# Attention of the first block: values taken unit by unit, the division moved behind them, the rotation in a bank of its own

**Trace summary.** The page is one execution under the profiler, slowest core; times in us unless marked ns, Lnnn a source line. Parts: engine busy times, 40 slices in busy tenths (PEclk is TensorE's granted clock), DMA queues, the critical chain, the costliest instruction groups (busy, mean ns, idle before and its releaser), DMA issues. The chain is left out here.

```text
span 4122.8 us, 51895 instructions
## 1 busy us (share of the span) xinstructions
PE 3922.3 (95%) x21121; PEld 2408.7 (58%) x21121; DVE 1655.6 (40%) x3076; ACT 856.8 (21%) x1680; POOL 679.8 (16%) x504
## 2 busy tenths in 40 slices
PE   7998899999999999899999999989999998999988
PEld 4565545555448666588845767767656545443333
DVE  2345343224764564443374656543234314111111
ACT  3224320000121333210103333331123201100000
POOL 0002212222420111033242423220002200000000
PEclk9999999999999999999999999999999998999999
DMA  5107611112541110164253011012400416999999
GB/s 179 41 1 283 221 41 62 62 62 97 173 129 57 47 31 26 62 243 170 91 183 70 27 32 29 22 33 103 126 1 1 164 44 251 406 421 422 422 421 373
DMA packets 323236, 580.09 MB, mean 141 GB/s; under 512 B 58829, under 2 KB 189229, under 8 KB 322361
## 3 DMA queue, kind: packets, MB, share of 16 engines
q1 hardware_dynamic: 323000, 576.77, 38.2%
HBM read 566.08 MB, written 10.63 MB: 140 GB/s over the span
## 5 line engine op out<-in xcount | busy, mean ns | idle before, releaser
L3440 PE MATMUL dn_ps<-room,dn_w 128*128 128x512 f32 (+1 forms) x616 | 230.9, 521 | 0.5 <-DVE dn_v_tok L3990 0.3
L972 PE MATMUL ffn_up_ps<-room 128*128 128x384 f32 (+1 forms) x704 | 203.9, 432 | 0.0
L972 PE MATMUL ffn_up_ps<-ffn_up_t,room 128*128 128x384 f32 (+1 forms) x704 | 196.7, 432 | 0.0
L5006 PE MATMUL experts_ps<-experts_ring,experts_xs 128*64 128x512 f32 (+1 forms) x768 | 162.4, 573 | 23.7 <-DMA experts_ring<-in_w_up 23.7
L2728 PE MATMUL hgrn_ps<-room,hgrn_w 128*128 128x512 f32 x372 | 170.4, 593 | 1.4 <-DVE hgrn_v L2983 0.9
L5006 PE MATMUL experts_ps<-experts_ring,room 128*64 128x512 f32 (+1 forms) x768 | 160.8, 569 | 9.9 <-DMA experts_ring<-in_w_up 9.4
L972 PEld LDWEIGHTS ffn_up_ps<-room 128*128 128x128 f32 x704 | 133.8, 190 | 55.7
L972 PEld LDWEIGHTS ffn_up_ps<-ffn_up_t,room 128*128 128x128 f32 x704 | 133.8, 190 | 55.7
L1058 DVE TENSOR_TENSOR room<-ffn_up_ps,room 128x384 f32<-128x384 f32 (+1 forms) x154 | 73.4, 489 | 222.2 <-PE ffn_up_ps L972 220.7
L5100 DVE TENSOR_TENSOR x_sb<-x_sb,experts_ps 128x512 f32<-128x512 f32 x56 | 38.5, 688 | 299.0 <-PE experts_ps L4941 299.0
L3440 PEld LDWEIGHTS dn_ps<-room,dn_w 128*128 128x128 f32 x616 | 113.1, 192 | 76.5 <-issue 67.0
(11 more groups left out here) (707 smaller groups left out, 7317.9 us busy)
## 6 DMA issues: line engine op xcount, KB each, us to landing
experts_ring<-in_w_gate SPq DMA_DIRECT2D x128, 704.0 KB, 15.3
experts_ring<-in_w_up SPq DMA_DIRECT2D x128, 704.0 KB, 16.9
experts_ring<-in_w_down SPq DMA_DIRECT2D x160, 512.0 KB, 14.1
att_wm<-in_mod_w SPq DMA_DIRECT2D x20, 2048.0 KB, 9.3
ffn_w<-in_ffn_w_down SPq DMA_DIRECT2D x37, 1024.0 KB, 4.9
ffn_up_wm<-in_ada_w SPq DMA_DIRECT2D x12, 2048.0 KB, 12.5
ffn_w<-in_ffn_w_up SPq DMA_DIRECT2D x22, 1024.0 KB, 7.6
ffn_front<-in_ffn_w_down SPq DMA_DIRECT2D x18, 1024.0 KB, 4.9
```

The source lines that it names most:

```text
L972: mm = nc.tensor.matmul(result(n, p), lhs[:, k, :], rhs[:, k, :], start=k == 0, stop=k == half - 1)
L3440: mm = nc.tensor.matmul(out, ahead.tile[:, k, :] if k < by_ahead else wt[:, h % 2, piece, k, :], hT[:, k, tok], start=k == 0, stop=k == KD ...
L5006: mm = nc.tensor.matmul(ps[out_rows, 3 * n + c, 0:b - a], xs_now[:, j, at:at + SLOTS], ring[:, w_at + a:w_at + b], start=j == 0, stop=j == ...
```

**Starting point.**

| what | value |
|---|---|
| median of 3 runs | 4128.84 us |
| profiled execution | 4124.59 us |
| its span | 4122.8 us |
| TensorE busy over the span | 3922.3 us (95%) |
| stretch of the attention, 340 to 376 us (first pair of heads) | TensorE busy 31.94 of 36.00, VectorE 19.15, ScalarE 17.71, GpSimd 10.58; granted clock 0.97 |
| 376 to 413 us (second pair) | TensorE busy 31.11 of 37.00, VectorE 20.92, ScalarE 19.89, GpSimd 13.92; granted clock 0.95 |
| 413 to 450 us (third pair) | TensorE busy 30.86 of 37.00, VectorE 21.36, ScalarE 18.65, GpSimd 13.73; granted clock 0.95 |
| 450 to 490 us (fourth pair) | TensorE busy 32.24 of 40.00, VectorE 14.03, ScalarE 18.36, GpSimd 12.69; granted clock 1.00 |

**Reference program.**

```python
def _softmax_attend(q, k, v):
    s = jnp.einsum('bhgqd,bhkd->bhgqk', q, k, preferred_element_type=jnp.float32) * (ATT_HEAD_DIM ** -0.5)
    p = jax.nn.softmax(s, axis=-1).astype(v.dtype)
    return jnp.einsum('bhgqk,bhkd->bhgqd', p, v)
...
    o_blocks = lax.map(lambda qb: _softmax_attend(qb, k_all, va), q_blocks)
...
    b_ctx = _softmax_attend(qa[:, :, :, :n_ctx], ka[:, :, :n_ctx], va[:, :, :n_ctx])
```

**Change tried.** The exponents are no longer divided. They are turned as they are, and after each unit the turned exponents become the stationary operand (128 keys by 128 queries) past which 64 columns of `av` stream, so that the result lies tokens by features. VectorE multiplies it by the reciprocal sums on its way out of PSUM (`leave`), TensorE turns it back (`turn_back`), and VectorE copies it home (`home`). The products of a unit are taken in the next unit, and the turn back in the one after. The rotation's matmul goes to bank 2, one of the banks of the scores. The modulation keeps bank 7 in columns of its own; its blocks move from positions 0, 1, 3, 4 of each pair (0 to 4 of the last, one more before the loop) to positions 0 to 4 of the first three pairs and 0 to 2 of the last. GpSimd has no work left in the loop, and ScalarE no store.

```diff
+            def values(u):
+                n_keys = keys_of(units[u][1])
+                taken(u)
+                for a in (1, 0):
+                    for kt in range(n_keys):
+                        mm = nc.tensor.matmul(ps[:, OTHER, a * DH:(a + 1) * DH], pT[:, u % 2, (1 - a) * n_keys + kt, :], av[:, kt, a * DH:(a + 1) * DH], start=kt == 0, stop=kt == n_keys - 1)
                 mm.then_inc(S["pv_done"], 1)
+
+            def turn_back(u, bank=OTHER):
+                pe.wait_ge(S["o_done"], u + 1)
+                nc.tensor.transpose(ps[:, bank, P:2 * P], o_tok[:, u % 2, :], ident).then_inc(S["o_turned"], 1)
...
             def other_free(u):
...
+                pe.wait_ge(S["mod_out"], mods_through(u - 1))
+                if u >= 2:
+                    pe.wait_ge(S["o_done"], u - 1)
+                if u >= 3:
+                    pe.wait_ge(S["stored"], u - 2)
...
                 if m == 0:
-                    pe.wait_ge(S["b_normed"], u + 1)
-                if m == 1 or t < CTX_TILES:
-                    pe.wait_ge(S["normed"], u + 1)
+                    pe.wait_ge(S["exp_done"], 2 * u + (1 if t >= CTX_TILES else 2))
+                if m == 1:
+                    pe.wait_ge(S["exp_done"], 2 * u + 2)
...
-                    nc.tensor.matmul(ps[:, OTHER, :], swap[:, :], raw[:, j + 1, CTX:], start=True, stop=True).then_inc(S["swapped"], 1)
+                    nc.tensor.matmul(ps[:, SWAP, :], swap[:, :], raw[:, j + 1, CTX:], start=True, stop=True).then_inc(S["swapped"], 1)
...
-                if at == LAT_UNITS:
-                    taken(u - 1)
-                    values(j, True)
...
-                if at == TILES - 1:
-                    taken(u)
-                    values(j, False)
...
+                else:
+                    other_free(u)
+                if u:
+                    values(u - 1)
+                if u >= 2:
+                    turn_back(u - 2)
+                if u in mod_of:
+                    modulate(mod_of[u], OTHER)
...
-                pool.wait_ge(S["inverted"], u + 1)
-                a = 0
-                flat = probs[:, u % 2, a, 0:keys_of(t) * P]
-                nc.gpsimd.tensor_scalar(flat, flat, st[:, u % 2, 3, a:a + 1], None, ALU.mult).then_inc(S["normed"], 1)
...
+            def leave(u):
+
+                if u >= 2:
+                    dve.wait_ge(S["o_turned"], u - 1)
+                if u in mod_of:
+                    dve.wait_ge(S["mod_mm"], mod_of[u] + 1)
+                if u >= 1:
+                    n = u - 1
+                    dve.wait_ge(S["pv_done"], n + 1)
+                    dve.wait_ge(S["inverted"], n + 1)
+                    nc.vector.tensor_tensor(o_tok[:, n % 2, :].rearrange("p (a f) -> p a f", a=2), ps[:, OTHER, 0:P].rearrange("p (a f) -> p a f", a=2),
+                                            inv[:, n % 4, :].unsqueeze(2).broadcast_to([P, 2, DH]), ALU.mult).then_inc(S["o_done"], 1)
+                if u >= 2:
+                    home(u - 2)
+                if u in mod_of:
+                    modulated(mod_of[u], OTHER)
+
+            def home(n, bank=OTHER):
+                j, t = units[n]
+                dve.wait_ge(S["o_turned"], n + 1)
+                nc.vector.tensor_copy(oT[:, j, t * P:(t + 1) * P], ps[:, bank, P:2 * P]).then_inc(S["stored"], 1)
...
-                nc.vector.reciprocal(s[:, 3, :], s[:, 2, :]).then_inc(S["inverted"], 1)
-                dve.wait_ge(S["inverted"], u + 1)
-                flat = probs[:, u % 2, 1, 0:keys_of(t) * P]
-                nc.vector.tensor_scalar(flat, flat, s[:, 3, 1:2], None, ALU.mult).then_inc(S["b_normed"], 1)
...
+                nc.vector.reciprocal(inv[:, u % 4, :], st[:, u % 2, 2, :]).then_inc(S["inverted"], 1)
+                if u:
+                    leave(u - 1)
```

More of the change, by code:

```diff
@@ L2051, in even_attention, with mods_through @@
     LAT_UNITS = TILES - CTX_TILES
-    OPENING, LOOP = 3, 4
     OPENING_BANKS = (7, 6)
-    TURN, OTHER = 6, 7
-    def mod_at(j):
-        return (0, 1, 3, 4) if j + 1 < PAIRS else (0, 1, 2, 3, 4)
+    TURN, OTHER, SWAP = 6, 7, 2
+    MOD_AT = {TURN: slice(0, MOD_PART), OTHER: slice(2 * P, 2 * P + MOD_PART)}
+    mod_of = {}
+    for u in range(len(units)):
+        if u % TILES < (5 if u < 3 * TILES else 3):
+            mod_of[u] = len(OPENING_BANKS) + len(mod_of)
+    def mods_through(u):
+        return len(OPENING_BANKS) + sum(x <= u for x in mod_of)
     jobs, jobs_through = [], {}
@@ L2084, in even_attention @@
         probs = sb("probs", 2, 2, N)
-        pT = sb("pT", 2 * TILES, LAT)
-        pTc = sb("pTc", 2 * CTX_TILES, CTX)
+        pT = sb("pT", 2, 2 * TILES, P)
+        o_tok = sb("o_tok", 2, P)
+        inv = sb("inv", 4, 2)
         sn = sb("scan_gain", 1)
@@ L2090, in even_attention @@
         n_mod = len(chunks)
-        assert n_mod == OPENING + sum(len(mod_at(j)) for j in range(PAIRS))
+        assert n_mod == len(OPENING_BANKS) + len(mod_of)
         wm = sb("wm", 2, KD, 512)
@@ L2095, in even_attention @@
         block, S = stack.enter_context(phase(nc, tag, "gain_in", "rope_in", "sel_in", "scan_gain_in", "marks_set", "ot_set", "squares", "ss_mm", "q_rows", "q_turned", "mean_done", "root_done", "rs_done", "rk_turned", "rk_copied", "rk_mm",
-                                             "k_scaled", "gained", "swapped", "roped", "scores", "max_done", "exp_done", "normed", "b_normed", "turned",
-                                             "taken", "pv_done", "stored", "inverted", "rotated", "top_done",
+                                             "k_scaled", "gained", "swapped", "roped", "scores", "max_done", "exp_done", "turned",
+                                             "taken", "pv_done", "o_done", "o_turned", "stored", "inverted", "rotated", "top_done",
                                              "scan_sq", "scan_sq_act", "scan_sum", "scan_mean", "scan_root", "scan_r", "scan_scaled", "scan_done", "scan_turned", "scan_taken", "mod_in*2", "bias_in", "mod_mm", "mod_out", "mod_stored", "x_in", "half_bank"))
@@ L2169, in modulate @@
                 pe.wait_ge(S["mod_in"][m % 2], 16 * (m // 2 + 1))
-                if m >= len(OPENING_BANKS):
-                    pe.wait_ge(S["mod_out"], m)
                 for k in range(KD):
                     for g in range(MOD_GROUPS):
-                        mm = nc.tensor.matmul(ps[MOD_ROWS[g], bank, 0:MOD_PART], mod.sc[:, mod.row:mod.row + 2, k], wm[:, m % 2, k, g * MOD_PART:(g + 1) * MOD_PART],
+                        mm = nc.tensor.matmul(ps[MOD_ROWS[g], bank, MOD_AT[bank]], mod.sc[:, mod.row:mod.row + 2, k], wm[:, m % 2, k, g * MOD_PART:(g + 1) * MOD_PART],
                                               start=k == 0, stop=k == KD - 1)
@@ L2286, in _ @@
             qk(0)
+            qk(1)
             modulate(1, OPENING_BANKS[1])
-            qk(1)
-            modulate(len(OPENING_BANKS), OTHER)
             for u, (j, t) in enumerate(units):
@@ L2297, in _ @@
                         qk(u + 2)
-                if t >= CTX_TILES:
-                    pe.wait_ge(S["taken"], jobs_of[u][1] + 1)
                 if at == 2 and j + 1 < PAIRS:
                     pe.wait_ge(S["gained"], j + 2)
-                    pe.wait_ge(S["mod_out"], OPENING + LOOP * j + 2)
-                    nc.tensor.matmul(ps[:, OTHER, :], swap[:, :], raw[:, j + 1, CTX:], start=True, stop=True).then_inc(S["swapped"], 1)
+                    nc.tensor.matmul(ps[:, SWAP, :], swap[:, :], raw[:, j + 1, CTX:], start=True, stop=True).then_inc(S["swapped"], 1)
                 if at in (1, 3) and j < TILES // 2:
@@ L2306, in _ @@
                     turn_scan(2 * j + at // 2)
[L2307 to L2310, removed]
-                if at == LAT_UNITS:
-                    taken(u - 1)
-                    values(j, True)
[L2314 to L2317, removed]
-                if at == TILES - 1:
-                    taken(u)
-                    values(j, False)
-            keep_busy(nc, ps[:, TURN, :].rearrange("p (a n) -> p a n", a=4), ident, ident.unsqueeze(1).broadcast_to([P, 4, P]), 4)
+                if t >= CTX_TILES:
+                    pe.wait_ge(S["taken"], jobs_of[u][1] + 1)
+                else:
[6 more added lines that the diff above has]
+                    modulate(mod_of[u], OTHER)
+            last = len(units) - 1
+            other_free(last + 1)
+            values(last)
+            turn_back(last - 1)
+            turn_back(last, TURN)
+            keep_busy(nc, ps[:, 0, :].rearrange("p (a n) -> p a n", a=4), ident, ident.unsqueeze(1).broadcast_to([P, 4, P]), 4)
         @block.scalar
@@ L2353, in _ @@
             act.wait_ge(S["scan_gain_in"], 16)
-            def store(j, lat):
-                act.wait_ge(S["pv_done"], 2 * j + (1 if lat else 2))
-                nc.scalar.copy(oT[:, j, CTX:] if lat else oT[:, j, 0:CTX], ps[:, OTHER, :] if lat else ps[:, OTHER, 0:CTX]).then_inc(S["stored"], 1)
             def exponents(u):
@@ L2372, in _ @@
```

(36 more changed lines are left out.)

**Predicted.** TensorE, in program order, was taken to pace the attention, busy 31 of every 37 us. Values 27 plus turns back 5 less waits 25 gave 7 us; tail added 2, clock gave back 2: 4136 us, range 4121 to 4150.

**Effect.** The kernel needs nearly the same time, 0.28% more.

After the change the kernel takes 4136.69 us, the median of 8 runs (4131.16 to 4144.59); the kernel before, run beside it, takes 4125.27 us (4121.89 to 4132.17). The ratio is 1.0028 with a 95% interval of 1.002 to 1.0037: slower by about 0.3%. The profiled execution after took 4131.16 us with a span of 4129.4 us, 6.6 us more than the span before; it is the fastest of its 8 runs.

What follows compares the result with a forecast made beforehand.

Steps and rivals of the forecast that it cites:

- 27 for the values: Attention, TensorE: values become 448 instructions at 119 ns, 53 us in place of 25.8, so 27 us more.
- 5 for turning the results back: Attention, TensorE: 24 added turns back of the results at about 0.15 to 0.25 us each, some 5 us.
- 2 for the tail: End of attention: last product divided, turned and copied before the next stage begins, 2 us added.
- 2 of clock: Attention: a denser TensorE may lift the clock from 0.95 and give back 2 us.
- 25 us of saved waits: Attention, TensorE: of 28.6 us waits for division, value store and rotation, some 25 us saved; exponents ready a unit earlier.
- The first turn comes a few us earlier: Attention's opening: one modulation block leaves it, so the first turn comes a few us earlier; that block moves into the loop.
- The way to a faster kernel that the forecast named: Attention: turns also lose bank 7 copy waits, loads pair nearer 100 ns; 10 us shorter, 4118 us; faster by over 0.2%: 0.19.

**Why the prediction was right, and which of its terms were not.**

The forecast was 4136 us, slightly slower; measured were 4136.7 us against 4125.3 us before (ratio 1.0028, interval 1.002 to 1.0037). The mechanism held: TensorE gets more work for the values than it saves in waits. But two sides of the sum were wrong and cancelled each other. The forecast had 32 us of added time on TensorE (27 for the values, 5 for turning the results back, 2 for the tail, in which the last result is divided, turned and copied before the next stage, less 2 of clock) against 25 us of saved waits. In the traces TensorE's busy time rose by 21.4 us and its idle time fell by 14.0 us; each side was some 11 us too large. That the sum still came out is luck. So is the hit to within 1 us: the forecast added 7 us to 4128.8 us, the median of the first three runs of before, while the medians of eight differ by 11.4 us, from 4125.3 us.

**The main cause, as forecast: the values cost TensorE twice as much.** The forecast said that 448 instructions with a 128 by 128 load cost some 119 ns each, though only 64 columns stream: 53 us in place of 25.8. The group measured 54.1 us busy. In steady state 24 of them take 2.62 us, 109 ns each, so the four latent units of a pair of heads hold TensorE for 10.5 us where one group of 512-column streams, with the wait behind it, took 6.06 us. With half of these instructions left out the kernel took 4123.0 us, no slower than before (ratio 0.9992, interval 0.9982 to 1.0001), and a pair at full clock fell from 42.45 to 36.70 us, 103 ns for each instruction left out. With the two operands exchanged, so that 64 columns are loaded and 128 stream, the 24 took 2.38 us: the price is not the load's alone. The Trainium skill, in "TensorE: Matmul & The Clock Gate", section "LDWEIGHTS (loading the stationary operand)", puts a load at its columns divided by 1.2 in ns, by which an estimate for 128 columns is 107 ns. The 109 ns of the trace lie near that; but by that rule 64 columns cost 53 ns, and the exchanged kernel's 99 ns do not show that saving.

**"Some 25 us of the waits are saved" was wrong; 14 us of idle time went.** Between the first scores and the next stage TensorE's idle time fell from 30.1 to 16.2 us, and 3.3 us of that fall lie ahead of the first turn. The forecast added up the waits for the division (9.5 and 9.2 us), the store of the values by ScalarE (6.3) and the rotation of the queries (3.6), and held that the exponents were ready a unit earlier. The first step that failed is the choice of rows: all but the last are rows of the weight load, which can sit idle while earlier matmuls still stream. The matmuls' own rows of the same stretch, 340 to 490 us before, are much smaller:

```profile
PE att_ps L2258 <- DVE att_probs L2497: 6.2, 3, 2.1
...
PE att_ps L2174 <- ACT room L2357: 2.7, 4, 0.7
...
PE att_ps L2258 <- POOL att_probs L2398: 1.2, 4, 0.7
```

With the 3.6 us of the rotation, a row of the matmuls already, they are 13.7 us in place of 28.6. The second step that failed is the overlap, as another release came right behind: with the division alone taken out of the kernel before, TensorE waited 1.6 us a pair for the exponents themselves, a pair fell by 0.7 us only (37.28 to 36.59), and the kernel took 4122.3 us (ratio 0.9991, interval 0.9982 to 1.0001). With the rotation moved besides, a pair was 35.37 us and the kernel took 4119.0 us. The division is worth more together with the longer units: with it put back into the changed kernel a pair grew from 42.45 to about 45.1 us and the next stage started 12.4 us later.

**"A denser TensorE may lift the clock and give back 2 us" was too small.** The granted clock of the stretch rose from 0.96 to 1.00. The scores' busy time fell from 55.0 to 50.4 us, that of the modulation from 40.3 to 38.6 and that of the turns (the exponents' transposes) from 34.6 to 33.8, 7.1 us together, for the same instructions. These sums overlap with neighbours, so 7 us is an upper bound. In the kernel before, the first two pairs took 38.60 and 38.92 us at clock 0.96, the third 37.28 at 1.00, and a modulation block ahead of the loop took 3.59 us in place of 1.93; these give 4.6 us, a smaller estimate.

**The turns back cost less than 5 us; the tail cost what was forecast.** Without the 24 of them a pair at full clock fell by 0.6 us (42.45 to 41.86), about 0.1 us each, and the last three pairs with the tail by 2.7 us. The kernel as a whole did not move (4137.7 us); in its trace the first pair gave the gain back. From the last turn of exponents to the next stage it is 8.95 us in place of 6.74, the 2 us of the forecast.

**"The first turn comes a few us earlier" was true, and the sum put it at nothing.** It came at 332.75 in place of 340.35 us, 7.6 us earlier. Part of that was spent at the modulation block behind the fifth unit, which waits for its weights:

```profile
370.48 1.93 PE L2175 MATMUL att_ps<-att_wm,conditions 128*2 128x128 f32 x64 [1.93 <-DMA att_wm<-in_mod_w]
```

Before, this block began at 371.33 us, so 0.85 us of the head start were left. Of the 7.6 us, 1.9 went to the block now done inside the loop, as forecast, and 1.9 to the wait for these weights; the other 3.8 us paid for the longer units and are a gain that the sum left out. From that block to the next stage the change lost 8.3 us (122.66 to 130.97). The same wait took 6.8 us in the kernel with half the products.

**The way to a faster kernel that the forecast named** was instructions at nearer 100 ns and turns that no longer wait for copies. The instructions cost 109 ns, and the turns still waited 4.1 us for copies.

**What stays open.** The traces differ by 6.6 us, the medians by 11.4. The profiled execution of after is the fastest of its 8; the granted clock over the whole span is 0.983 in it and 0.979 in the slowest, of 4144.59 us. In another kernel of the same form (without the turns back) the wait for these weights was followed by half the clock, and the next pair's first block came 13.0 us later in place of 10.6; whether that is what slows the other executions of after was not shown.

**What to carry to other kernels.**

Before shortening a matmul's stream, count instructions: here an f32 matmul pair of load and 64-column stream cost 109 ns. The change halved the columns that stream and took 448 instructions in place of 128; the values' busy time doubled, though real waits went away. Do not add up the waits of an in-order engine as a gain. Read the matmul's own rows and not those of its load (1.2 us against 9.5 in the waits for GpSimd), then take one wait away in thought and ask which other release comes right behind it: here it was the exponents, and a pair gained 0.7 us without the division. A head start can be cut short by the next transfer: here 1.9 of 7.6 us went there.

**What the runs showed of the hardware that I had not expected.**

A wait of TensorE of about 2 us can cost more than itself. With the division put back into the changed kernel, 1.94 us of idle time were followed by a granted clock of 0.50, that is 1.2 in place of 2.4 GHz, and by scores of 2.93 us in place of 1.56. In the kernel with half the products the idle stretch of 6.8 us before the modulation block ended in the same way: from 366 to 377 us the granted clock was 0.53. It is not so each time: in the kernel before, three waits of 2.07 us were followed by scores of 2.34, 2.86 and 1.56 us, and in the changed kernel the block behind the 1.93 us wait for weights ran at full clock. No run shows what decides.

```profile
366.00:377.00 11.00, 5.97 (x73) 4.15 (x75) 0.69 (x3) 1.56 (x3) 0.00 (x0) 0.53 0.79 283
```

GpSimd's division slowed an unrelated product on VectorE. The product of the scan's result with its gate, 128 by 512 with two SBUF inputs, first before, then after:

```profile
L2468 DVE TENSOR_TENSOR room<-room 128x512 f32<-128x512 f32 x6 | 6.7, 1110 | 0.2
```

```profile
L2447 DVE TENSOR_TENSOR room<-room 128x512 f32<-128x512 f32 x6 | 4.2, 692 | 0.2
```

Before, five of the six fell inside a division on GpSimd and took 1.19 to 1.20 us each; the sixth fell outside and took 0.69. In the kernel before without the division the mean is 692 ns, as with GpSimd idle after. The Trainium skill, in "GPSIMD Engine Reference", section "1. Specifications", says that GpSimd's SBUF interfaces are shared with VectorE and that instructions with two SBUF inputs contend; this trace agrees. Being inside a division is not enough, though: with the division put back into the changed kernel, two of the three products inside one took 0.69 us. VectorE was busy for 19 to 21 us of each 36 to 37 us stretch in the first three pairs, and no run shows that this cost the kernel time.
